# One transformer layer on eight cores: the links of each output row spread over attention steps, and the early feed-forward halves moved behind the attention

### Which function is being tuned?

```python
def merge_heads(oa, ob, g_a, g_b, w_out):
    return jnp.concatenate([rmsnorm(oa, g_a), rmsnorm(ob, g_b)], axis=-1) @ w_out

def conv_ffn(h, w_up, conv_w, conv_b, w_down):
    u = h @ w_up
    up = jnp.pad(u, ((0, 0), (1, 1), (0, 0)))
    u = up[:, :-2] * conv_w[0] + up[:, 1:-1] * conv_w[1] + up[:, 2:] * conv_w[2] + conv_b
    gate, val = jnp.split(u, 2, axis=-1)
    return (jax.nn.silu(gate) * val) @ w_down

# prompt: 16 sequences of 256 rows; sample: 2 grids of 1024 rows; D_MODEL 1024, D_FF 2816
sh1, sc1, gt1, sh2, sc2, gt2 = adaln(c_ctx[None], w_mod[l], b_mod[l])
h = modulate(rmsnorm(xp, g_mix_pre[l]), sh1, sc1)
qa, ka, va, qb, kb, vb = project(h, w_in[l])
oa = ctx_self_attn(qa[:, :, :, None, :], ka, va, None)
ob = ctx_self_attn(qb.reshape(Bp, L, KV_B, G_B, HEAD_DIM), kb, vb, sink_b[l])
xp = xp + gt1 * rmsnorm(merge_heads(oa, ob, g_grp_a[l], g_grp_b[l], w_out[l]), g_mix_post[l])
h = modulate(rmsnorm(xp, g_ffn_pre[l]), sh2, sc2)
xp = xp + gt2 * rmsnorm(conv_ffn(h, w_up[l], conv_w[l], conv_b[l], w_down[l]), g_ffn_post[l])
# the sample xs: the same with modulation from c, rope, neighbourhood attention on the 8 heads
# of oa, window attention on the 8 heads of ob, and cached context keys and values
...
```

### Which lines change?

- The norms of the sample window (4 to 9) are split into a square-sum (`nq`), a root (`nl`) and a scaling (`nx`), taken by twos; the odd ones' sums go to VectorE.
- Both attentions are one woven list of 52 units. For each prompt tile `wo`, the statistics (`ys`), the gated sum with the sum of squares of the next norm (`yy`), `nl`, `nx` and `t2` stand in steps of their own. The two `wo` halves of a tile fill one pair of banks, and `ys` and `yy` are single instructions over 1024 columns in place of two over 512.
- The modulation weights are asked for in another order (MOD_NEXT), and w_out is issued after `qaO` 3, no longer after `qb` 3.
- The ten `uP` halves, six of which stood inside the sample's attention, all stand at its end and behind it. They write to tiles of their own (`te`), and their silus and products (`si`) stand behind the last `uP`. aTa moves to the memory of w_out, so the ring of up weights has 12 buffers for 14, and four transfers of w_down are issued with its last ones.

```diff
-NWU = 14
+NWU = 12
...
-    for t in range(4):
-        s += [("V", t), ("ns", 4 + t)]
-    s += [("tp", 4), ("ns", 8), ("tp", 5), ("ns", 9), ("tp", 6), ("tp", 7), ("tp", 8), ("tp", 9), ("mod", 1)]
+    s += [("V", 0), ("nq", 4), ("nq", 5), ("V", 1), ("nl", 4), ("nl", 5), ("nx", 4), ("nx", 5), ("nq", 6), ("nq", 7), ("V", 2)]
+    s += [("tp", 4), ("V", 3), ("tp", 5), ("nl", 6), ("nl", 7), ("nx", 6), ("nx", 7), ("nq", 8), ("nq", 9), ("tp", 6), ("tp", 7)]
+    s += [("nl", 8), ("nl", 9), ("nx", 8), ("nx", 9), ("tp", 8), ("tp", 9), ("mod", 1)]
     s += [("kaW", c, g) for c in range(4) for g in range(2)] + [("qaO", c) for c in range(4)]
 
-    s += weave(attn(0, NUP), {
-        0: [("vaW", 0)], 1: [("gt", 4), ("gt", 5)], 2: [("vaW", 1)], 3: [("qb", 0)], 4: [("qb", 1)], 5: [("cm", 8)],
-        6: [("qb", 2)], 7: [("qb", 3)], 8: [("vaW", 2)], 9: [("cm", 9), ("kbW", 0)], 10: [("kbW", 1), ("qbO", 0)],
-        11: [("cm", 6), ("qbO", 1)], 12: [("vaW", 3)], 13: [("vbW",), ("vx",)], 14: [("cm", 7), ("qbO", 2)], 15: [("vaW", 4)],
-        16: [("qbO", 3), ("wo", 0, 0)], 17: [("wo", 0, 1)], 18: [("vaW", 5)]})
-    s += weave(attn(NUP, NUP + len(UNITS_O)), {
-        1: [("wo", 1, 0)], 2: [("wo", 1, 1)], 3: [("ns", 10)], 5: [("t2", 0)], 6: [("wo", 2, 0)], 7: [("wo", 2, 1)],
-        8: [("gt", 10)], 9: [("ns", 11)], 10: [("t2", 1), ("gt", 11)], 12: [("wo", 3, 0)], 13: [("wo", 3, 1)],
-        14: [("ns", 12)], 16: [("t2", 2)], 17: [("ns", 13)], 19: [("t2", 3)], 20: [("m2P",)], 22: [("uP", 0)], 26: [("uP", 1)],
-        30: [("uP", 2)], 34: [("uP", 3)], 37: [("uP", 4)], 38: [("uP", 5)]})
-    s += [("wh",), ("wo", 4, 0), ("wo", 4, 1), ("h1",), ("wo", 5, 0), ("wo", 5, 1), ("uP", 6), ("ns", 14), ("h2",), ("uP", 7), ("ns", 15)]
-    s += [("t2", 4), ("t2", 6), ("uP", 8), ("t2", 5), ("uP", 9), ("m2O",)]
+    s += weave(attn(0, NUP + len(UNITS_O)), {
+        0: [("vaW", 0)], 1: [("gt", 4), ("gt", 5)], 2: [("vaW", 1)], 3: [("qb", 0)], 4: [("qb", 1)], 5: [("kbW", 0), ("kbW", 1)],
+        6: [("qb", 2)], 7: [("qb", 3)], 8: [("vaW", 2), ("cm", 8)], 9: [("qbO", 0)], 10: [("qbO", 1)], 11: [("vaW", 3), ("cm", 9)],
+        12: [("qbO", 2)], 13: [("qbO", 3)], 14: [("vaW", 4), ("gt", 10)], 15: [("vaW", 5)], 16: [("vbW",), ("vx",), ("cm", 7)],
+        17: [("wo", 0, 0)], 18: [("wo", 0, 1)], 19: [("ys", 0)], 20: [("yy", 0)], 21: [("wo", 1, 0)], 22: [("nl", 10), ("wo", 1, 1)],
+        23: [("ys", 1), ("nx", 10)], 24: [("yy", 1)], 25: [("t2", 0), ("gt", 11)], 26: [("nl", 11)], 27: [("nx", 11)], 28: [("t2", 1)],
+        29: [("wo", 2, 0)], 30: [("wo", 2, 1)], 31: [("ys", 2)], 32: [("yy", 2)], 33: [("wo", 3, 0)], 34: [("nl", 12), ("wo", 3, 1)],
+        35: [("ys", 3), ("nx", 12)], 36: [("yy", 3)], 37: [("t2", 2)], 38: [("nl", 13), ("cm", 6)], 39: [("nx", 13)], 40: [("t2", 3)],
+        41: [("m2P",)], 53: [("uP", 0), ("uP", 1)]})
+    s += [("uP", 2), ("uP", 3), ("wh",), ("wo", 4, 0), ("wo", 4, 1), ("ys", 4), ("h1",), ("wo", 5, 0), ("wo", 5, 1), ("yy", 4), ("uP", 4), ("ys", 5)]
+    s += [("nl", 14), ("h2",), ("yy", 5), ("uP", 5), ("nx", 14), ("t2", 4), ("t2", 6), ("uP", 6), ("uP", 7), ("nq", 15), ("nl", 15), ("nx", 15), ("t2", 5)]
+    s += [("uP", 8), ("m2O",), ("uP", 9)]
+    s += [("si", g) for g in range(LEAD)]
...
-        elif k == "wo" and st[1] in (4, 5):
-            b = (2 * (st[1] - 4) + st[2],)
+        elif k == "wo":
+            b = (2 * (st[1] - 4 if st[1] >= 4 else 3) + st[2],)
...
 CMS = [st for st in SCHED if st[0] == "cm"]
-MODS = [st for st in SCHED if st[0] in ("cm", "gt") and st[1] >= 4]
+MOD_NEXT = {4: 8, 8: 10, 10: 6, 5: 9, 9: 7, 7: 11}
...
-    aTa_ = Arena(nc, v_lo, wm_lo)
+    aTa_ = Arena(nc, R1 + 8192, R1 + 16384)
...
+    te_ = Arena(nc, wm_lo, wm_lo + 12416)
+    te = [te_.take("te%d" % i, [128, 2, 512], F32) for i in range(3)]
+    tf_ = Arena(nc, v_lo, wm_lo)
+    te += [tf_.take("te%d" % i, [128, 2, 512], F32) for i in range(3, 5)]
...
+        def y_stats(y):
+            act.wait_ge(pe_wo, (y, 1))
...
+            act.e.activation(out=yjunk[:], in_=y_wide(y), func=AF.Square, accum_out=smY[:, y % 4, 0:1]).then_inc(act_y.h, act_y.tick(("ysq", y)))
+            act.wait_ge(act_y, ("ysq", y))
+            y_root(y, smY[:, y % 4, 0:1], epsb[:, 0:1])
...
-            if k != "uO" and g >= 2:
-                act.wait_ge(pool_a, g - 2)
+            if k == "uC":
+                act.wait_ge(pool_a, g - 2 if g >= LEAD + 2 else 2)
+            if k == "uP":
+                act.wait_ge(pe_wo, (3, 1))
+                act.wait_ge(pe_cm, ("cm", 6))
...
-            if gv:
-                act.wait_ge(dve_ffn, ("taps", (k, u - 1)))
-                t0 = tap_views((k, u - 1))[0]
-                act.e.activation(out=t0, in_=t0, func=AF.Silu).then_inc(act_ffn.h, act_ffn.tick(("silu", k, g)))
...
+            dve.e.scalar_tensor_tensor(out=yt[:], in0=y_wide(y), scalar=smY[:, y % 4, 3:4], in1=Gbc[:, rr, :], op0=ALU.mult,
+                                       op1=ALU.mult).then_inc(dve_y.h, dve_y.tick(("yst", y)))
+            dve.wait_ge(dve_y, ("yst", y))
+            dve.e.tensor_tensor(out=rows_, in0=rows_, in1=yt[:], op=ALU.add).then_inc(dve_y.h, dve_y.tick(("x", y)))
...
+            elif k == "yy":
+                gated_row(st[1])
+                i = NORM_OF_Y[st[1]]
+                if NORM_SUM[i] == "dve":
+                    norm_sum(i)
...
-            elif st == ("qb", 3):
-
-                pool.wait_ge(pe_pj, ("qb", 3))
+            elif st == ("qaO", 3):
+
+                pool.wait_ge(pe_pj, ("qaO", 3))
                 pool.e.dma_start(out=wo[:].rearrange("p c n -> p (c n)"), in_=di["w_out"].ap()).then_inc(l_wo.h, l_wo.tick("all", 16))
                 pool.e.dma_start(out=SWM[:], in_=di["swmask"].ap()).then_inc(l_swm.h, l_swm.tick("all", 16))
-            elif k in ("gt", "cm") and st in MODS[:6]:
+            elif k in ("gt", "cm") and st[1] in MOD_NEXT:
                 pool.wait_ge(pe_cm, st)
-                load_mod(MODS[MODS.index(st) + 2][1])
+                load_mod(MOD_NEXT[st[1]])
...
                 pool.wait_ge(pe_wo, (5, 1))
                 for g in range(10, NWU):
                     load_up(g)
...
+                for _ in range(4):
+                    load_down(nwd)
+                    nwd += 1
+            elif k == "si" or k in ("uC", "uO") and st[1] % 2:
```

More of the change, by code:

```diff
@@ L210, in bank_table @@
         k = st[0]
-        if k in ("ns", "mod", "m2P", "m2O", "fin", "h1", "h2"):
+        if k in ("ns", "nq", "nl", "nx", "ys", "yy", "si", "mod", "m2P", "m2O", "fin", "h1", "h2"):
             continue
@@ L376, in emit @@
     ytmp = [a.take("ytmp%d" % i, [128, D], F32) for i in range(2)]
-    yjunk = [a.take("yjunk%d" % i, [128, 512], BF16) for i in range(2)]
+    yjunk = a.take("yjunk", [128, D], BF16)
+    djunk = yjunk
     xn_lo = a.pos
@@ L764, in tensor_program, with y_wide @@
                 down(st)
+    def y_wide(y):
+        return pp[BANKS[("wo", y, 0)][0] // 2].ap()
     def y_banks(y):
-        if y < 7:
-            return [ps[BANKS[("wo", y, hf)][0]] for hf in range(2)]
         b = 2 * DOWN_PP[y - 7]
@@ L778, in tap_views @@
         if k == "uP":
-            return ta[g % 2][gv][:, 0:512], ps[b], 512
+            return te[g][:, gv, :], ps[b], 512
         if k == "uO":
@@ L829, in plain, with norm_sum @@
             return act.e.activation(out=o, in_=i, func=AF.Copy)
-        def norm_stats(i):
+        def norm_sum(i):
             rows_, p = norm_rows(i)
-            sm = smN[0:p, i % 4, :]
             if i < 4:
@@ L838, in norm_stats @@
             else:
-                act.wait_ge(dve_y, ("x", Y_OF_NORM[i], 1))
+                act.wait_ge(dve_y, ("x", Y_OF_NORM[i]))
             if i >= 4:
                 act.wait_ge(dve_norm, ("xn", i - 4))
-            if i < 10:
-                act.e.activation(out=junk[0:p, :], in_=rows_, func=AF.Square, accum_out=sm[:, 0:1]).then_inc(act_norm.h, act_norm.tick(("ssq", i)))
+            act.e.activation(out=junk[0:p, :], in_=rows_, func=AF.Square, accum_out=smN[0:p, i % 4, 0:1]).then_inc(act_norm.h, act_norm.tick(("ssq", i)))
@@ L844, in norm_stats, with norm_root @@
+        def norm_root(i):
+            sm = smN[:, i % 4, :]
+            if NORM_SUM.get(i, "act") == "dve":
+                act.wait_ge(dve_norm, ("ssq", i))
+            else:
                 act.wait_ge(act_norm, ("ssq", i))
-            else:
-                act.wait_ge(dve_norm, ("ssq", i))
-            act.e.activation(out=sm[:, 1:2], in_=sm[:, 0:1], func=AF.Ln, scale=1.0 / D, bias=epsb[0:p, 0:1]).then_inc(act_norm.h, act_norm.tick(("ln", i)))
+            act.e.activation(out=sm[:, 1:2], in_=sm[:, 0:1], func=AF.Ln, scale=1.0 / D, bias=epsb[:, 0:1]).then_inc(act_norm.h, act_norm.tick(("ln", i)))
@@ L848, in norm_stats, with y_root @@
             act.wait_ge(act_norm, ("ln", i))
             act.e.activation(out=sm[:, 1:2], in_=sm[:, 1:2], func=AF.Exp, scale=-0.5).then_inc(act_norm.h, act_norm.tick(("rstd", i)))
[L851 to L854, removed]
```

(104 more changed lines are left out.)

3 lines of the change are left out of this document (1 added, 2 removed).

### What does the profiler show before the change?

One profiled execution on the slowest core, in us unless ns is written; L12 is line 12 of the kernel. 1 busy time (PEld: TensorE's weight loads), 2 busy tenths in 40 slices (PEclk: granted clock), 3 DMA queues, 4 the chain that ended last, 5 costly groups with the idle time before them and its releaser, 6 DMA issues.

```text
span 478.4 us, 7573 instructions; the slowest of 8 cores (474.2 to 478.4 us)
## 1 busy us (share of the span) xinstructions
PE 361.9 (76%) x2698; PEld 193.9 (41%) x2698; DVE 210.8 (44%) x365; ACT 205.9 (43%) x368; POOL 111.9 (23%) x148
## 2 busy tenths in 40 slices
PE   0131994799973876785859584499989999999994
PEld 0121553464442433342424242266645655544441
DVE  1122134223463244325521447658857877622242
ACT  4220148427743244353665654345535555331211
POOL 8100311002371321022210121116734333400000
PEclk9999998699988787886789898889989999999998
DMA  8999999998999864444820009308999910001112
GB/s 168 192 171 150 147 284 183 213 256 141 195 175 162 160 110 79 89 88 90 146 44 0 0 1 191 75 2 123 158 176 173 183 26 2 0 24 65 45 45 88
DMA packets 19685, 55.25 MB, mean 115 GB/s; under 512 B 1824, under 2 KB 8384, under 8 KB 17728
## 3 DMA queue, kind: packets, MB, share of 16 engines
q0 software_dynamic: 13840, 43.11, 53.4%
q1 hardware_dynamic: 5808, 11.65, 8.0%
HBM read 88.94 MB, written 5.78 MB: 198 GB/s over the span
## 4 chain that ended last, share of the span: by engine, by line
PE 61%; DMA 14%; DVE 9%; ACT 8%; issue 6%; POOL 2%; ACTq 0%; DVEq 0%; POOLq 0%
PE pp L514 13%; PE pp L694 12%; PE pp L712 11%; DMA wka<-w_a 9%; PE pp L699 8%; DMA wm<-w_mod 5%; PE pp L759 4%; PE pp L691 3%; PE pp L677 2%; PE pp L506 1%; PE pp L633 1%; DVE ytmp L1010 1%; DVE junk L978 1%; ACT junk L843 1%; DVE h2T L986 1%
## 5 line engine op out<-in xcount | busy, mean ns | idle before, releaser
L880 ACT ACTIVATE ta<-pp,cst_s 128x772 f32<-128x772 f32 (+1 forms) x44 | 41.6, 945 | 68.2 <-PE pp L699 54.0
L694 PE MATMUL pp<-h2T,wu 128*128 128x512 bf16 x272 | 66.0, 387 | 2.7 <-DVE ta L1031 2.7
L1028 DVE SCALAR_TENSOR_TENSOR ta<-pp,cst_s,ta 128x771 f32<-128x771 f32 (+1 forms) x44 | 42.2, 958 | 46.6 <-ACT ta L880 46.4
L910 ACT ACTIVATE PT<-pp 128x516 bf16<-128x516 f32 (+5 forms) x52 | 41.7, 811 | 38.5 <-PE pp L598 22.5
L506 PE MATMUL pp<-identb,xn 128*128 128x128 bf16 x128 | 14.9, 294 | 50.9 <-DVE xn L983 44.7
L699 PE MATMUL pp<-h2T,wu 128*128 128x260 bf16 (+1 forms) x352 | 46.1, 279 | 4.5 <-DVE h2T L1164 4.5
L712 PE MATMUL pp<-wd,aTb 128*128 128x512 bf16 x204 | 46.1, 379 | 0.9 <-POOL aTb L1278 0.9
L1278 POOL TENSOR_TENSOR aTb<-ta,ta 128x772 bf16<-128x772 f32 x17 | 31.0, 1823 | 64.1 <-DVE ta L1031 55.9
L1031 DVE SCALAR_TENSOR_TENSOR ta<-pp,cst_s,ta 128x771 f32<-128x771 f32 (+1 forms) x44 | 42.2, 959 | 4.6
L699 PEld LDWEIGHTS pp<-h2T,wu 128*128 128x128 bf16 x352 | 34.8, 99 | 17.7 <-issue 5.5
L694 PEld LDWEIGHTS pp<-h2T,wu 128*128 128x128 bf16 x272 | 26.9, 99 | 29.5 <-issue 5.1
(11 more groups left out here) (196 smaller groups left out, 594.1 us busy)
## 6 DMA issues: line engine op xcount, KB each, us to landing
wm<-w_mod POOLq DMA_DIRECT2D x12, 1024.0 KB, 22.5
wu<-w_up POOLq DMA_DIRECT2D x22, 512.0 KB, 9.9
wd<-w_down POOLq DMA_DIRECT2D x11, 512.0 KB, 24.7
HB<-nabias POOLq DMA_DIRECT2D x4, 580.5 KB, 8.1
xP<-xp SPq DMA_DIRECT2D x4, 512.0 KB, 12.5
xws<-xw POOLq DMA_DIRECT2D x4, 512.0 KB, 63.9
Gbc<-gsc SPq DMA_DIRECT2D x2, 1024.0 KB, 13.4
wo<-w_out POOLq DMA_DIRECT2D x1, 2048.0 KB, 22.5
```

The lines of the kernel that those rows point to most:

```text
L694: pe.e.matmul(ps[b], lhsT=w[:, kc, gv, :], rhs=h2T[:, kc, 0:512], start=(kc == 0), stop=(kc == 7))
L880: act.e.activation(out=t_, in_=pu, func=AF.Identity, bias=cbT[:, ch:ch + 1], scale=cwT[:, ch, 1:2]).then_inc(act_ffn.h, act_ffn.tick(("mid ...
L910: act.e.activation(out=PT[u % 4][:, :, 0:width], in_=src, func=AF.Exp).then_inc(act_attn.h, act_attn.tick(("exp", u)))
L1028: dve.e.scalar_tensor_tensor(out=at(t_, 1, n), in0=at(pu, 0, n - 1), scalar=cwT[:, ch, 0:1], in1=at(t_, 1, n), op0=ALU.mult, op1=ALU.add). ...
```

### What were the times without the change?

| | |
|---|---|
| time before | 481.42 us, median of 2 runs (480.29 to 482.56) |
| the profiled execution's own time | 479.48 us |
| its span on the slowest core | 478.4 us |
| TensorE busy | 361.9 us (76%) |
| VectorE busy | 210.8 us (44%) |
| ScalarE busy | 205.9 us (43%) |
| GpSimd busy | 111.9 us (23%) |
| chain that ended last | PE 61%, DMA 14%, DVE 9%, ACT 8%, issue 6% |

### What happened to the run time?

New time over old: 0.9374, so faster.

The changed kernel takes 459.17 us (median of 11 runs, 449.27 to 468.99) against 481.07 us (median of 10 runs, 479.54 to 482.95): faster. The ratio is 0.9374, with a 95% interval of 0.9342 to 0.9406, which is 451 us on the 481.07 us of before. Such late cores are new with the change, and the fourth experiment bears on them.

The account below looks back on a forecast made before the run. TensorE was taken as held by waits, not work, between the prompt's attention and the main feed-forward stage. 481 - 22 - 2 - 8 - 4 + 8 + 3 = 456 us, 458 with unfilled pair ends; range 446 to 473 us.

Parts of the forecast that it names:

- about 22 us of TensorE's waits: Between the prompt's attention and the main feed-forward stage, the rebuilt order was to take 22 us of waits off.
- counted a removed wait one for one: From 150 to 210 us, where TensorE is held by waits, each wait removed moves the end by its full length.
- waits in reach: Waits for xn, modulation weights, ytmp and smY ahead of the tail: about 28 us that the rebuild could remove.
- one of xn: One wait for xn, of 5.6 us at most, lies in the tail behind the attention, outside the rebuild's reach.
- spreading the links of each row over steps: Each prompt row's projection, statistics, gated sum, norm and transposes spread over several attention steps: part of the 22 us off.
- 8 us for them: Six feed-forward halves leave the sample's attention: 11 us of TensorE, counted as 8 off since they partly filled waits.
- 4 us for table loads: Two pairs of table loads, 1.28 us each, leave the chain with the halves: about 4 us off after overlap.
- added 8 us in the tail: Six halves enter the tail, where their taps share VectorE with the norm chain: 9 us, of which 8 are added.
- The 2 us of the window norms: Norms before 90 us, with squares on ScalarE on the chain of waits, may give 2 us more.
- The 3 us for deferred silus: Five deferred silus and their products ahead of the main stage cost some 3 us.
- the weights can't all come sooner: At 150 to 180 us the DMA share is still 0.82, so of about 28 us in reach only 22 come off.
- asking for w_out sooner: Fetching w_out earlier is part of the rebuild aimed at the waits, with 22 us off for the whole rebuild.

Follow-up runs that it names:

- the fourth experiment: The changed kernel with w_out and the window mask issued behind qb 3 again, as in the kernel before, all else kept: 448.26 us, ratio 0.9306.

### Why was the prediction right, and which of its steps were wrong?

The forecast of 458 us, 446 to 473 us, held: the kernel measured 459.17 us in the median, and 451 us by the ratio. The main cause is two things of like size, both in the order of TensorE's work between the prompt's attention and the main feed-forward stage. The places of the steps in the attention lists (two lists made one, and the order of the modulation weights with them) are worth 20.5 us: with all of them put back and the rest of the change kept, both with the transfer of w_out issued late, the kernel took 468.77 us for 448.26 us. The other is the early halves. A half is the up projection of the prompt's 512 rows for 128 columns, eight matmuls of 1.84 us together. Four of the ten stood between units of the sample's attention. With none there, but two more at its end and two more in the tail behind it, 15 us are won: moved alone in the kernel before, the halves gave 465.78 us for 481.48 us; put back in the changed kernel with w_out late (five between units, one at the end, four in the tail) they cost 14.5 us. The remaining new forms (wide statistics, late silus, window norms by twos, tiles of their own) cost 3.0 us together, 468.77 us for 465.78 us. Fetching w_out early costs 3 us by the ratio, 451 us for 448, and 11 us in the median. These figures are differences along one row of kernels (481.1 us before, 465.8 with the halves moved, 468.8 with the new forms, 448.3 with the new places, 451 with w_out early), so they add up by construction. What tests them is that the halves were worth nearly the same in both surroundings.

- That about 22 us of TensorE's waits can be removed was right as a total and wrong in kind. From the first matmul on the window's keys to the halo rows, by the medians of the eight cores, TensorE's idle time was 44.3 us before, 37.9 us with the halves moved alone and 25.8 us in the change. So what the change adds to the moved halves is 12 us of idle time, and 6 us of busy time (134.8 to 128.8 us). The prediction counted a removed wait one for one and gave the clock nothing: between the first w_out matmul and the modulation the granted clock rose from 0.78 to 0.90.
- Of the waits in reach, the prediction put one of xn, of at most 5.6 us, in the tail behind the attention. There were two, 7.8 us together, so about 26 us and not 28 were ahead of it.
- That spreading the links of each row over steps is what removes the waits was wrong: with the links joined again behind the output projection and TensorE's order kept, that stretch took 57.2 us for 57.0 (read from the stage, since late transfers ahead of it blurred the time). What counts is the distance in TensorE's own order, and the single list: split into two lists again, which adds two steps without new scores, the kernel took 454.64 us for 448.26.
- The halves were the step that failed. The prediction took 8 us for them and 4 us for table loads off in the attention and added 8 us in the tail, 4 us net; measured were 15 to 16. The 12 us off came out in size, 13.5 us measured with the move alone, but not from its terms: not six halves leave that stretch but two (3.7 us), for two of the six stood at the end of the attention already and two more went there. On one core the rest of its 13.6 us was 6.5 us of idle time and about 3.4 us of a higher clock, 0.99 for 0.87. The added 8 us weren't there. They were the taps of six halves, but only two are new to the tail, which took four before. And with six for four it went from 35.6 to 34.9 us: TensorE has idle room there while ScalarE and VectorE work through the norms, and taps of 0.75 us on VectorE in between didn't lengthen their chain. Also, the main stage then began at a granted clock of 1.00 for 0.83 and took 163.8 us for 167.2, which the prediction had at nothing.
- The table loads (1.28 us each, for ScalarE to change between exp and silu) were a true cost in the kernel before, but not the main reason for the move's worth: with the silus late, and so with no load inside the attention, the halves put back still cost 10 us between the modulation and the halo rows, where the move alone had given 13.5. The difference may be the loads.
- The 2 us of the window norms weren't there: the first matmul on the window's keys starts at 86.2 us for 85.7. The 3 us for deferred silus ahead of the main stage can't be told apart. Against the kernel with the halves moved alone, tail and main stage together are 4.8 us longer in the change (203.5 for 198.7 us), but the silus, the wide statistics and the split norms weren't tried one by one.
- That the weights can't all come sooner was right. That asking for w_out sooner does harm wasn't seen: it shares the DMA engines with rope_k, the 514 KB table for rotating the window's keys, which landed in 7.1 to 25.2 us by core in the changed kernel and in 38.0 us on one core of a variant, and the projection that needs it had been moved forward. The waits were 5.2 to 9.3 us on five cores, and 19.4 us on that one. With w_out issued as late as before, the time was 448.26 us, within 1 us in four runs, for 459.17 us over a range of 20 in eleven. The middle of the forecast lies so near the median by luck: the unforeseen price of the early w_out hides about as much as the halves gave beyond it.

### What carries over to other kernels?

Filler work for TensorE belongs where it waits for a long serial chain of other engines (here the norms behind the attention), not inside a loop in which it and ScalarE hand each other short pieces: four halves of 1.84 us moved out of that loop gave 15 us, and the tail that took in two of them did not grow by them. Judge an order by TensorE's own sequence, not by how finely the other engines' links are cut, and count the clock with the waits. When a transfer is asked for sooner, look which small transfer that is needed first shares the engines with it, on every core and over several runs, since the slowest core sets the time.

### What did the runs show of the hardware?

- A gap can cost more than its length, by the granted clock. One list in place of two removed 0.9 us of idle and 4.7 us of busy time on one core, 1.9 and 3.5 us by the medians of eight (clock 0.84 to 0.91 on that core, a mean between the levels 1.2 and 2.4 GHz).
- The clock with which a full stage begins isn't set by the order of the instructions alone. The first 10 us of the main stage were granted 0.83 on all eight cores before, 1.00 on all eight with the halves moved alone, and 0.73 on all eight with six halves back and w_out late. In the change five cores began at 1.00 behind a tail of 37.6 us, and three at 0.72 to 0.73 behind one of 39.2 us with the same work; their main stage took 167.8 us for 165.0 to 166.0 us. What parted them wasn't found.
- One transfer of 514 KB took from 7.1 to 38.0 us on two cores of the same chip in the same execution, with the same 2,048 KB transfer in flight beside it, which itself took 17.9 and 19.0 us, and two of 1,024 KB behind that. A 128 KB transfer issued by SyncE just ahead of it took 5.8 and 24.8 us. In the changed kernel the three cores on which the big transfer was issued 3.4 us or more behind the small one had it in 7.1 to 12.6 us, the five with 2.8 us or less in 21.3 to 25.2 us; but on other cores of variants 3.2 us went with 38.0 us and 2.3 us with 11.0 us, so the head start alone doesn't decide it. Why the small one was hit on some cores and not on others stays open.
